# The routing of a mixture-of-experts layer: the table of tiles ahead of the rows' weights, and the weights behind the first row tile's transposes and low part

## What was changed

On VectorE, the operations that make the rows' weights and the three PICK products move from ahead of the table to behind it, and the read of `src_row` moves in among the first table operations. The four operations that turn PD into `row_wt` move behind `row_low(0)`. On TensorE, the 16 matmuls of the weights move from ahead of the wait for the table to behind the transposes of the first row tile. No operation is added or removed, but for one statement that only counts a semaphore.

```diff
--- before.py
+++ after.py
@@ -1467,31 +1467,6 @@
                 tt(PLACE, over(rank_f, P), co("iota128").unsqueeze(1).to_broadcast([P, 2 * NT, P]), ALU.is_equal)
                 v.drain()
                 tt(PICK[:, :, 0:TILES], PICK[:, :, 3 * TILES:4 * TILES], over(who, TILES), ALU.mult).then_inc(inv_a, 1)
-                v.wait_ge(rt_a, at(rt_a, 1))
-                ts(m8, m12[:, 1, :], 1.0, None, ALU.add)
-                v.drain()
-                nc.vector.reciprocal(m12[:, 2, :], m8)
-                v.drain()
-                tt(m12[:, 3, :], m12[:, 1, :], m12[:, 2, :], ALU.mult)
-                v.drain()
-                nc.vector.tensor_copy(wpart[:, 0, :], weight)
-                v.drain()
-                tt(rest, weight, wpart[:, 0, :], ALU.subtract)
-                v.drain()
-                ts(wpart[:, 1, :], rest, WSTEP, None, ALU.mult)
-                v.drain()
-                stt(rest, rest, WSTEP, wpart[:, 1, :], ALU.mult, ALU.subtract)
-                v.drain()
-                ts(wpart[:, 2, :], rest, WSTEP, None, ALU.mult)
-                v.drain()
-                v.wait_ge(inv_mm, at(inv_mm, 1))
-                ts(src_row[:, :], PC[:, 0, 0:TILES], co("tokid")[:, 0:1], 2.0 * T, ALU.add, ALU.add).then_inc(inv_ok, 1)
-                for i in range(3):
-                    tt(PICK[:, :, (i + 1) * TILES:(i + 2) * TILES], PICK[:, :, 3 * TILES:4 * TILES],
-                       over(wpart[:, i, :], TILES), ALU.mult)
-                    v.drain()
-                v.sem_inc(inv_a, 1)
-
                 exq = small[:, 256:256 + TILES * E]
                 tt(tabf[:, TILES + 1:TILES + 2], tabf[:, TILES + 1:TILES + 2], tabf[:, TILES:TILES + 1], ALU.add)
                 has, begin = (small[:, 192 + 16 * i:208 + 16 * i] for i in range(2))
@@ -1499,6 +1474,8 @@
                 ts(has, ntl, 0.0, None, ALU.is_gt)
                 nc.vector.tensor_copy(tabf[:, TAB_C:TAB_C + 1], tabf[:, TAB_W - 1:TAB_W])
                 tt(t3(exq, TILES), cum.unsqueeze(1).to_broadcast([P, TILES, E]), over(co("iota128")[:, 0:TILES], E), ALU.is_le)
+                v.wait_ge(inv_mm, at(inv_mm, 1))
+                ts(src_row[:, :], PC[:, 0, 0:TILES], co("tokid")[:, 0:1], 2.0 * T, ALU.add, ALU.add).then_inc(inv_ok, 1)
                 v.drain()
                 nc.vector.tensor_reduce(tabf[:, 0:TILES], t3(exq, TILES), AX.X, ALU.add)
                 nc.vector.tensor_copy(tabf[:, TILES:TILES + 1], cum[:, E - 1:E])
@@ -1518,14 +1495,28 @@
                 v.drain().then_inc(tab_ok, 1)
 
 
-                v.wait_ge(inv_mm, at(inv_mm, 2))
-                ts(row_wt[:, :], PD[:, 1, 2 * TILES:3 * TILES], 1.0 / WSTEP, None, ALU.mult)
-                v.drain()
-                tt(row_wt[:, :], row_wt[:, :], PD[:, 1, TILES:2 * TILES], ALU.add)
-                v.drain()
-                stt(row_wt[:, :], row_wt[:, :], 1.0 / WSTEP, PD[:, 1, 0:TILES], ALU.mult, ALU.add)
-                v.drain()
-                ts(row_wt[:, :], row_wt[:, :], UN / ALPHA, None, ALU.mult).then_inc(inv_ok, 1)
+                v.wait_ge(rt_a, at(rt_a, 1))
+                ts(m8, m12[:, 1, :], 1.0, None, ALU.add)
+                v.drain()
+                nc.vector.reciprocal(m12[:, 2, :], m8)
+                v.drain()
+                tt(m12[:, 3, :], m12[:, 1, :], m12[:, 2, :], ALU.mult)
+                v.drain()
+                nc.vector.tensor_copy(wpart[:, 0, :], weight)
+                v.drain()
+                tt(rest, weight, wpart[:, 0, :], ALU.subtract)
+                v.drain()
+                ts(wpart[:, 1, :], rest, WSTEP, None, ALU.mult)
+                v.drain()
+                stt(rest, rest, WSTEP, wpart[:, 1, :], ALU.mult, ALU.subtract)
+                v.drain()
+                ts(wpart[:, 2, :], rest, WSTEP, None, ALU.mult)
+                v.drain()
+                for i in range(3):
+                    tt(PICK[:, :, (i + 1) * TILES:(i + 2) * TILES], PICK[:, :, 3 * TILES:4 * TILES],
+                       over(wpart[:, i, :], TILES), ALU.mult)
+                    v.drain()
+                v.sem_inc(inv_a, 1)
 
                 before_last = v.value_load(tab[0:1, TILES + 2:TILES + 3], min_val=E - 2, max_val=TILES - 3)
                 last = before_last + 1
@@ -1554,6 +1545,14 @@
                     stt(WK[:, 512:1024], PA[:, 1, :], UN, WK[:, 0:512], ALU.mult, ALU.mult).then_inc(hid_ok, 1)
 
                 row_low(0)
+                v.wait_ge(inv_mm, at(inv_mm, 2))
+                ts(row_wt[:, :], PD[:, 1, 2 * TILES:3 * TILES], 1.0 / WSTEP, None, ALU.mult)
+                v.drain()
+                tt(row_wt[:, :], row_wt[:, :], PD[:, 1, TILES:2 * TILES], ALU.add)
+                v.drain()
+                stt(row_wt[:, :], row_wt[:, :], 1.0 / WSTEP, PD[:, 1, 0:TILES], ALU.mult, ALU.add)
+                v.drain()
+                ts(row_wt[:, :], row_wt[:, :], UN / ALPHA, None, ALU.mult).then_inc(inv_ok, 1)
                 eo_low(e0)
                 hidden(0)
                 row_low(1)
@@ -2039,12 +2038,6 @@
                 for i in range(2 * NT):
                     q = mm(PC[:, 0, 0:TILES], PLACE[:, i, :], PICK[:, i, 0:TILES], start=i == 0, stop=i == 2 * NT - 1)
                 q.then_inc(inv_mm, 1)
-                pe.wait_ge(inv_a, at(inv_a, 2))
-                pe.sem_inc(passed, 1)
-                for i in range(2 * NT):
-                    q = mm(PD[:, 1, 0:3 * TILES], PLACE[:, i, :], PICK[:, i, TILES:4 * TILES], start=i == 0,
-                           stop=i == 2 * NT - 1)
-                q.then_inc(inv_mm, 1)
                 pe.wait_ge(tab_ok, at(tab_ok, 1))
                 pe.sem_inc(passed, 1)
                 before_last = pe.value_load(tab[0:1, TILES + 2:TILES + 3], min_val=E - 2, max_val=TILES - 3)
@@ -2091,6 +2084,11 @@
 
                 pe.wait_ge(inv_ok, at(inv_ok, 1))
                 transpose_rows(0, True)
+                pe.wait_ge(inv_a, at(inv_a, 2))
+                for i in range(2 * NT):
+                    q = mm(PD[:, 1, 0:3 * TILES], PLACE[:, i, :], PICK[:, i, TILES:4 * TILES], start=i == 0,
+                           stop=i == 2 * NT - 1)
+                q.then_inc(inv_mm, 1)
                 first_product(0, loads(pe, 0))
                 transpose_rows(1)
                 transpose_hidden(0)
```

More of the change, by code:

```diff
@@ L1469, in _ @@
                 tt(PICK[:, :, 0:TILES], PICK[:, :, 3 * TILES:4 * TILES], over(who, TILES), ALU.mult).then_inc(inv_a, 1)
+                exq = small[:, 256:256 + TILES * E]
+                tt(tabf[:, TILES + 1:TILES + 2], tabf[:, TILES + 1:TILES + 2], tabf[:, TILES:TILES + 1], ALU.add)
+                has, begin = (small[:, 192 + 16 * i:208 + 16 * i] for i in range(2))
+                tt(begin, cum, ntl, ALU.subtract)
+                ts(has, ntl, 0.0, None, ALU.is_gt)
+                nc.vector.tensor_copy(tabf[:, TAB_C:TAB_C + 1], tabf[:, TAB_W - 1:TAB_W])
+                tt(t3(exq, TILES), cum.unsqueeze(1).to_broadcast([P, TILES, E]), over(co("iota128")[:, 0:TILES], E), ALU.is_le)
+                v.wait_ge(inv_mm, at(inv_mm, 1))
+                ts(src_row[:, :], PC[:, 0, 0:TILES], co("tokid")[:, 0:1], 2.0 * T, ALU.add, ALU.add).then_inc(inv_ok, 1)
+                v.drain()
+                nc.vector.tensor_reduce(tabf[:, 0:TILES], t3(exq, TILES), AX.X, ALU.add)
+                nc.vector.tensor_copy(tabf[:, TILES:TILES + 1], cum[:, E - 1:E])
+                ts(tabf[:, TILES + 2:TILES + 3], cum[:, E - 1:E], -2.0, None, ALU.add)
+                v.drain()
+                ts(tabf[:, 0:TILES], tabf[:, 0:TILES], float(E - 1), None, ALU.min)
+                tt(t3(exq, TILES), begin.unsqueeze(1).to_broadcast([P, TILES, E]), over(co("iota128")[:, 0:TILES], E), ALU.is_le)
+                v.drain()
+                tt(t3(exq, TILES), t3(exq, TILES), has.unsqueeze(1).to_broadcast([P, TILES, E]), ALU.mult)
+                v.drain()
+                nc.vector.tensor_reduce(tabf[:, TAB_C + 1:TAB_W], t3(exq, TILES), AX.X, ALU.add)
+                v.drain()
+                ts(tabf[:, TAB_C + 1:TAB_W], tabf[:, TAB_C + 1:TAB_W], tabf[:, TAB_C:TAB_C + 1], None, ALU.add)
+                v.drain()
+                nc.vector.tensor_copy(tab[:, :], tabf[0:1, :])
+                v.drain().then_inc(tab_ok, 1)
                 v.wait_ge(rt_a, at(rt_a, 1))
@@ L1493, in _ @@
                 v.sem_inc(inv_a, 1)
-                exq = small[:, 256:256 + TILES * E]
-                tt(tabf[:, TILES + 1:TILES + 2], tabf[:, TILES + 1:TILES + 2], tabf[:, TILES:TILES + 1], ALU.add)
-                has, begin = (small[:, 192 + 16 * i:208 + 16 * i] for i in range(2))
-                tt(begin, cum, ntl, ALU.subtract)
-                ts(has, ntl, 0.0, None, ALU.is_gt)
-                nc.vector.tensor_copy(tabf[:, TAB_C:TAB_C + 1], tabf[:, TAB_W - 1:TAB_W])
-                tt(t3(exq, TILES), cum.unsqueeze(1).to_broadcast([P, TILES, E]), over(co("iota128")[:, 0:TILES], E), ALU.is_le)
-                v.drain()
```

(23 more changed lines are left out.)

## What the kernel has to compute

```python
def grouped_moe(x, w_router, b_router, w_e_in, w_e_out):
    xt = x.reshape(T, D)                                   # 1024 tokens x 1024
    probs = jax.nn.softmax((xt @ w_router + b_router).astype(jnp.float32), axis=-1)
    grouped = probs.reshape(T, N_GROUPS, EXPERTS_PER_GROUP)
    g_sel = jnp.argmax(jnp.max(grouped, axis=-1), axis=-1)
    in_group = jnp.take_along_axis(grouped, g_sel[:, None, None], axis=1)[:, 0]
    top_p, top_i = lax.top_k(in_group, TOP_K)              # TOP_K = 2
    expert = g_sel[:, None] * EXPERTS_PER_GROUP + top_i
    weight = top_p / jnp.sum(top_p, axis=-1, keepdims=True)
    flat_e = expert.reshape(-1)
    order = jnp.argsort(flat_e)
    tok = order // TOP_K
    xs = xt[tok]
    group_sizes = jnp.bincount(flat_e, length=N_EXPERTS).astype(jnp.int32)
    h = lax.ragged_dot(xs, w_e_in, group_sizes)            # 1024 -> 2 x 512
    h_gate, h_up = jnp.split(h, 2, axis=-1)
    y = lax.ragged_dot(jax.nn.silu(h_gate) * h_up, w_e_out, group_sizes)
    y = y * weight.reshape(-1)[order][:, None].astype(y.dtype)
    return jnp.zeros_like(xt).at[tok].add(y.astype(xt.dtype))
```

## Baseline

| | before |
|---|---|
| time, median of 3 runs | 3029.14 us (3028.87 to 3040.99) |
| the profiled execution's own time | 3028.08 us |
| its span | 3026.4 us |
| PE busy | 2771.5 us, 92% |
| DVE busy | 1536.7 us, 51% |
| ACT busy | 1176.2 us, 39% |
| POOL busy | 265.8 us, 9% |
| mean granted TensorE clock | 0.96 |
| HBM traffic | 132 GB/s over the span |

### Its profile

How to read it: one execution, slowest core, us unless ns; L and a number is a source line. 1 busy time by engine, 2 the same in 40 slices (tenths; PEclk the granted TensorE clock), 3 DMA queues, 4 the chain that set the end, 5 groups by cost and what they waited for, 6 DMA issues and landing times.

```text
span 3026.4 us, 47343 instructions
## 1 busy us (share of the span) xinstructions
PE 2771.5 (92%) x15812; PEld 1447.8 (48%) x15813; DVE 1536.7 (51%) x2439; ACT 1176.2 (39%) x1886; POOL 265.8 (9%) x224
## 2 busy tenths in 40 slices
PE   5999999999999689999869999999999995999993
PEld 3545554554444335454435555545544443444541
DVE  3243474344345677656543344633443466478664
ACT  3234413222232256646542444132222321477664
POOL 0000000000000014222200000000000000133320
PEclk8999999999999889999969999999999997999997
DMA  7200001111114379987832000111111153699975
GB/s 259 70 2 29 29 18 36 53 36 53 53 50 176 144 264 326 330 280 228 260 114 70 25 5 29 36 36 35 53 36 53 63 202 119 231 332 368 346 262 146
DMA packets 150761, 397.55 MB, mean 131 GB/s; under 512 B 13684, under 2 KB 58912, under 8 KB 149888
## 3 DMA queue, kind: packets, MB, share of 16 engines
q1 hardware_dynamic: 132960, 326.54, 29.8%
q0 software_dynamic: 14816, 54.12, 7.1%
q10 hardware_dynamic: 2816, 14.68, 1.3%
HBM read 342.86 MB, written 56.63 MB: 132 GB/s over the span
## 4 chain that ended last, share of the span: by engine, by line
PE 78%; DVE 6%; issue 5%; ACT 3%; PEld 3%; DMA 2%; DVEq 1%; ACTq 0%; PEldq 0%; SPq 0%; POOL 0%; POOLq 0%
PE PA L2067 15%; PE PA L1622 10%; PE PA L1623 10%; PE PA L1624 10%; PE PB L2086 7%; PE PC L1616 4%; PE PB L1624 3%; PE PB L1623 3%; PE PB L1622 3%; PE PD L1622 2%; PE PD L1624 1%; PE PD L1623 1%; DVE WK L1119 1%; PE PA L1740 1%; PEld PA L1622 1%
## 5 line engine op out<-in xcount | busy, mean ns | idle before, releaser
L2067 PE MATMUL PA<-XT,RA 128*128 128x512 f16 x2304 | 510.2, 382 | 9.7 <-DVE RA L1042 6.3
L1622 PE MATMUL PA<-XT,W 128*128 128x512 f16 x1216 | 463.0, 381 | 10.2 <-DVE W L1042 9.5
L1623 PE MATMUL PA<-XT,W 128*128 128x512 f16 x1216 | 462.8, 381 | 0.0
L1624 PE MATMUL PA<-XT,W 128*128 128x512 f16 x1216 | 462.3, 380 | 0.0
L2067 PEld LDWEIGHTS PA<-XT,RA 128*128 128x128 f16 x2304 | 226.0, 98 | 276.3 <-issue 14.6
L1042 DVE SCALAR_TENSOR_TENSOR XT<-OT,XT 128x1024 f16<-128x1024 f32 x256 | 294.9, 1219 | 39.9 <-ACT XT L900 39.9
L824 ACT ACTIVATE WK<-PA,bT 128x512 f32<-128x512 f32 x128 | 87.9, 687 | 494.9 <-PE PA L1624 494.4
L1042 DVE SCALAR_TENSOR_TENSOR W<-W 128x512 f16<-128x512 f32 (+2 forms) x320 | 199.9, 661 | 145.8 <-ACT W L653 134.2
L2086 PE MATMUL PB<-W,WK 128*128 128x512 f16 x1152 | 259.3, 382 | 6.7 <-DVE W L1042 4.4
L900 ACT ACTIVATE XT<-OT 128x1024 f16<-128x1024 f32 x240 | 230.8, 1043 | 45.1 <-issue 42.2
L1275 DVE SCALAR_TENSOR_TENSOR MKV<-WK,PB 128x512 f32<-128x512 f32 x96 | 66.0, 688 | 338.5 <-PE PB L1624 338.5
(11 more groups left out here) (361 smaller groups left out, 4146.0 us busy)
## 6 DMA issues: line engine op xcount, KB each, us to landing
OT<-in_w_e_in_dram SPq DMA_DIRECT2D x256, 512.0 KB
RA<-in_w_e_out_dram SPq DMA_DIRECT2D x128, 512.0 KB
W<-in_w_in_dram SPq DMA_DIRECT2D x104, 512.0 KB, 4.7
W<-in_w_branch_dram SPq DMA_DIRECT2D x32, 256.0 KB, 4.9
W<-in_w_out_dram SPq DMA_DIRECT2D x16, 512.0 KB, 5.2
x_rows<-RC SPq DMA_DIRECT2D x16, 512.0 KB, 5.2
y_sum<-RC SPq DMA_DIRECT2D x16, 512.0 KB, 5.8
OT<-y_sum SPq DMA_DIRECT2D x16, 512.0 KB, 4.2
```

The lines of the kernel that those rows point to most:

```text
L1622: mm(dst, lhs(0), rhs(0), start=first, stop=False)
L1623: mm(dst, lhs(0), rhs(1), start=False, stop=False)
L1624: return mm(dst, lhs(1), rhs(0), start=False, stop=last)
L2067: q = mm(PA[:, half, :], ROWS[:, a, k * P:(k + 1) * P], EIS[:, b, k, half * HALF:(half + 1) * HALF], start=k == 0 and a + b == 0, stop=k = ...
```

## Expected

The prediction took the routing's chain of small VectorE operations, with TensorE nearly idle, as the bound. 3029.1 less 6.1 for earlier products and 0.5 for the clock gave 3022.5 us, range 3018.5 to 3027.5.

## Timing with the edit

About level: a run takes 0.2% less time than it did.

| | before | after |
|---|---|---|
| time, median (runs) | 3034.94 us (20: 3028.31 to 3041.79) | 3028.58 us (20: 3021.45 to 3041.13) |
| ratio to before | | 0.998, 95% interval 0.9971 to 0.999 |
| the profiled execution's own time | 3028.08 us | 3022.48 us |
| its span | 3026.4 us | 3020.8 us |
| DVE busy, PE busy | 1536.7 us, 2771.5 us | 1536.4 us, 2771.8 us |

The kernel became 6.4 us faster by the medians, 6.1 us by the ratio (interval 3.0 to 8.8 us), where a gain of 6.6 us was forecast. The forecast of the absolute time missed: 3028.58 us lies above the upper bound, 3027.5. The three runs known ahead of the prediction had their median at 3029.14; with 20 runs the same kernel's median is 3034.94.

The account below looks back on a forecast made before the run.

Parts of the forecast that it names:

- the base: Whole kernel: the time before the change, taken as 3029.1 us, from which the gains were subtracted.
- the earlier starts of the product: Routing, both layers: first product starts 3.1 us earlier in layer 0, about 3.0 in layer 1; 6.1 us in all.
- The earlier table: Layer 0's routing: table starts at about 1058.45 and ends near 1063.6 us, 4.15 earlier.
- The gather nearly ties with the table: Layer 0's routing: src_row gains 0.9 us, gather lands near 1065.2, TensorE may start near 1065.6, 4 us gained.
- VectorE reaches the low part late: Layer 0: chain, PICK and register reads hold VectorE to 1069.7 us, ScalarE ready at 1068.65; product at 1070.95, not 1074.07.
- The clock, allowed 0.5 us: First product, both layers: matmuls just ahead may shorten its stretch at clock 0.50 or not; 0.5 us gain allowed.
- The forecast's way to slower: First product's 48 matmuls all at 0.50: 20.5 us instead of 12.55, costing 5 per layer, giving 3039; slower had chance 0.02.
- All of the gain reaches the end: After the routing: TensorE's matmuls fill the chain of waits, so the 6.1 us reach the kernel's end.

## Looking back

### Why the absolute time missed and the gain came as forecast

**The main cause of the gain.** The first row tile's transposes need two things from VectorE, the table (then 1.9 us of register reads on TensorE) and `src_row` (then the gather). Before, about 4.5 us of work for the rows' weights stood ahead of the table, from 1058.35 to 1062.83, and nothing needs those weights until ScalarE evacuates the first tile's second product. With them behind the table, the table's copy ended at 1063.32 us instead of 1067.76, the transposes started at 1065.21 instead of 1069.65, and the first product at 1070.77 instead of 1074.07. Counted from the last operation in common, the first product starts 3.28 us earlier in layer 0 and 3.37 in layer 1, 6.65 in all. The medians of 20 runs fell from 3034.94 to 3028.58 us, ratio 0.998 (0.9971 to 0.999). These positions come from one trace of each kernel; kernels with only half of the change agree with the kernel before within 0.04 us in them.

**The step that failed: the base.** The forecast was 3029.1 - 6.1 - 0.5 = 3022.5 us with a range of 3018.5 to 3027.5. The 3029.1 was the median of three runs, 3028.87, 3029.14 and 3040.99. Two close values were taken for the kernel's level, and the third lay 12 us higher. Twenty runs gave the same kernel 3034.94, from 3028.31 to 3041.79, and the changed one 3028.58, from 3021.45 to 3041.13. So the base stood 5.8 us too low, nearly as much as the whole gain; from the median of 20 runs the same sum gives 3034.9 - 6.6 = 3028.3. The range reached only 5.0 us above the forecast, less than the base's error. Even 20 runs don't fix the base to a microsecond: 31 other runs of the same kernel had their median at 3032.95.

**That the gain came so close is in part luck.** The interval of the gain is 3.0 to 8.8 us, and the forecast's terms were off both ways: 6.1 us for the earlier starts of the product measured 6.65, 0.5 us for the clock measured 0.07, and of the 6.81 us in absolute trace times 5.6 reached the end of the span.

What the spread goes with: in the 20 runs of the changed kernel the mean granted clock runs from 0.962 (3021.45 and 3022.34 us) over 0.957 (3028.44 to 3031.82, six runs) to 0.953 (3041.13). The correlation is -0.94, and a straight line through them gives 1.9 us for each 0.001 of the clock. In the 31 runs of the kernel before it is -0.91 and 1.9 us as well. Part of it arises far from the change: in six traces of kernels that are alike up to there, the routing of layer 0 is reached 4.0 us apart. The clock over the first 50 us was 0.98 in the trace where it comes first and 0.90 in the one where it comes last. In the Trainium skill's account ("TensorE: Matmul & The Clock Gate", section "What's actually happening") the engine's clock has two levels, 1.2 and 2.4 GHz, so a mean between them is a mixture of stretches at each. The traces agree: stretches at 0.50 and at 1.00, with values between only in windows where it changes. What makes one execution spend more time at 0.50 than another was not tested.

**The earlier table: right.** An end near 1063.6 us was forecast; it was 1063.32.

**The gather nearly ties with the table: right, and which of the two bounds differs by layer.** The forecast had the read of `src_row` 0.9 us earlier, the gather landing at 1065.2 and the transposes at 1065.6. The read came 1.22 us earlier and the transposes started at 1065.21. The profile names the gather as what ended their wait, but in layer 0 they started 1.89 us after the table's copy, the same as before, and by an estimate from its issue at 1060.35 and the 4.30 us that the same gather took to land in the kernel named next, it had landed at about 1064.65. In layer 1 they started 2.08 us after the table against 1.72 before, so there the gather cost 0.36 us. A kernel with the same work up to this point, but the weights' chain moved further back, shows the same: the gather landed 0.59 us before the transposes in layer 0 and 0.04 us before them in layer 1. With the read of `src_row` put behind the table, but all else as changed, the gather did hold the transposes of layer 0, until 5.64 us after the table, and 0.96 us of the 6.65 was left in the trace. Its ratio to before, 0.9993 (0.9979 to 1.0007), agrees, but by time alone it can't be told from that of the changed kernel. So the early place of that read, one operation of 0.24 us, is a necessary part of the change.

**VectorE reaches the low part late: right.** The forecast had the chain and PICK end at 1068.0, two register reads of 1.7 us (TensorE's in layer 1; in layer 0 TensorE's took 1.9), and the low part at 1069.7. It started at 1069.41, behind 1.72 us in which VectorE waited for nothing that the profile shows (its two register reads stand there), where ScalarE's part was ready at 1068.23. With the chain moved behind the low part as well, the wait was gone and the product started 1.11 us earlier in layer 0 and 0.59 in layer 1. That kernel took 3020.89 us against 3032.95 for before on the same chip, ratio 0.9967 (0.9953 to 0.9981); this is more than the earlier starts in the trace explain. Its eight runs all had a high mean clock (0.960 to 0.963), and whether the change has a part in that is not shown.

**Both engines' orders are needed.** With VectorE's new order alone, TensorE still stood at its wait for the weights' PICK products, ahead of its wait for the table, until 1067.8 us: 3029.83 us against 3032.95, ratio 1.0002 (0.9985 to 1.0018), product 0.04 us earlier. With TensorE's new order alone the table came as late as before: 3030.89 us, ratio 0.9997 (0.9982 to 1.0012), product 0.04 us earlier. For neither half is a gain shown: both intervals hold 1, and the product's start stayed.

**The clock, allowed 0.5 us: too much here, but it can matter.** The first product's 48 matmuls took 12.49 us against 12.55 in layer 0 and 11.83 against 11.84 in layer 1. The forecast's way to slower, a whole first product at 0.50, did not come: the clock rose after about 4 us in layer 0, as before. With TensorE's new order alone, though, the clock had risen before the first product of layer 0, which then took 10.53 us, while that of layer 1 took 12.66. Over the traces of the six kernels this product took 10.53 to 13.00 us in layer 0 and 11.83 to 12.68 in layer 1, so the clock alone moved the end of one product by up to 2.5 us, against a gain of 3.3 us per layer. What sets it is not shown. For the price of that case the Trainium skill ("TensorE: Matmul & The Clock Gate", section "Wait — 56ns, not 53.3ns?") gives 426.7 ns for 512 columns at the low clock and 215.7 ns at the high one; the traces agree, with weight loads of the first product 0.43 us apart at 0.50 (1071.60, 1072.03, 1072.45) and 48 matmuls in 10.36 us, 0.216 us each, at 1.00.

**All of the gain reaches the end: nearly.** Of 6.81 us in absolute trace times, 0.58 went within layer 1's expert tiles and 0.56 with a longer row scatter at the end, and the span fell by 5.6. One pair of traces can't tell whether this belongs to the change.

### What to carry to other kernels

In a stretch where the big engine waits on a chain of small operations, list what its next instruction needs and put everything else behind it, on every engine whose program order holds it; one engine's half of such a change can be worth nothing. Then ask what ends the wait next: here the gather landed almost together with the end of the register reads, and a single misplaced read would have cost 5.7 of 6.65 us. And when a forecast is for an absolute time, a far value among three runs is part of the kernel's spread: forecast the difference, and let the range hold the base's error too.

### What the runs showed of the hardware that was not expected

- TensorE's register reads of the table and the matmuls ahead of them overlapped. The transposes started 1.89 us after the 16 matmuls began, with 1.46 us of matmuls between, and 1.88 us after the table where no matmuls stood between. In layer 1 both were 1.69 us.
- VectorE's two register reads, between its last PICK product and the low part, took about as long: 1.72 us in layer 0 and 1.46 in layer 1 in which it was idle.
- The gather of one row tile took 4.20 to 4.49 us from its issue to its landing, where two kernels show it in both layers, while POOL's span for it was 1.09 to 1.22 us.
- The first product of layer 0, 48 matmuls, took 10.53 us in one trace and 13.00 in another, by when the clock rose.
- The releaser named for a wait can be work that had no part in it: taking the four row_wt operations away from where the profile named them moved the transposes by 0.01 us. And a gather was named where it had landed 0.59 us before the transposes started.
